# Merges of a three-branch gated sum moved from GpSimd to VectorE in an eight-core Trainium2 encoder layer

## What was changed

VectorE issues the merges itself, each right behind its product: the first merges of tiles 1 to 3 and the second merges of all four tiles, 56 instructions on each core. GpSimd keeps the first merges of tile 0, and its waits on `freed` in front of the weight loads that it issues. The wait for the last feed-forward product of the tile before (`mgT` shares memory with `h2`) moves along to VectorE.

```diff
+        def merge(t, ot):
+            j, n = t["j"], t["n"]
+            u = tf_at[("b2", j, ot)]
+            freed(v, ("b", j, 2, ot))
+            v.tensor_tensor(out=m2T[:, ot, 0:n], in0=m2T[:, ot, 0:n], in1=tf[:, u % 3, 0:n], op=ALU.add).then_inc(s_ma, 1)
+
         def back(t):
...
                 for ot in range(4):
                     product(t, 2, ot)
+                    merge(t, ot)
                     if ot < 2:
                         chunk_columns(ot)
             full_wait(v, ("glu", j, 3))
...
             if j:
                 for ot in range(4, 8):
                     product(t, 2, ot)
+                    merge(t, ot)
+            full_wait(v, ("y", j, 3))
+            if j:
+                full_wait(v, ("gt", j - 1, NFF - 1))
             for ot in range(8):
                 product(t, 0, ot)
+                u = tf_at[("b0", j, ot)]
+                v.wait_ge(s_ma, 8 * j + ot + 1)
+                freed(v, ("b", j, 0, ot))
+                v.tensor_tensor(out=mgT[:, ot, 0:n], in0=m2T[:, ot, 0:n], in1=tf[:, u % 3, 0:n], op=ALU.add).then_inc(s_mg, 1)
...
                     load_last(ot // 2 - 1)
-                po_.tensor_tensor(out=m2T[:, ot, 0:n], in0=m2T[:, ot, 0:n], in1=tf[:, u % 3, 0:n], op=ALU.add).then_inc(s_ma, 1)
+                if j == 0:
+                    po_.tensor_tensor(out=m2T[:, ot, 0:n], in0=m2T[:, ot, 0:n], in1=tf[:, u % 3, 0:n], op=ALU.add).then_inc(s_ma, 1)
             full_wait(po_, ("y", j, 3))
-            if j:
-                full_wait(po_, ("gt", j - 1, NFF - 1))
             for ot in range(8):
-                u = tf_at[("b0", j, ot)]
-                po_.wait_ge(s_ma, 8 * j + ot + 1)
                 freed(po_, ("b", j, 0, ot))
                 if j == NM - 1 and ot in (1, 3, 5):
                     load_last(4 + ot // 2)
-                po_.tensor_tensor(out=mgT[:, ot, 0:n], in0=m2T[:, ot, 0:n], in1=tf[:, u % 3, 0:n], op=ALU.add).then_inc(s_mg, 1)
```

## What the kernel has to compute

```python
h = rmsnorm(x, p['g_pre1'])
z = h @ p['w_in']
...
gates = jax.nn.sigmoid(h @ p['w_gate'] + p['b_gate']).reshape(bsz, L, N_BRANCH, D_MODEL)
merged = (gates[:, :, 0] * (y_ssm @ p['w_br_ssm'])
          + gates[:, :, 1] * (y_pool @ p['w_br_pool'])
          + gates[:, :, 2] * (y_mem @ p['w_br_mem']))
x = x + rmsnorm(merged @ p['w_out'], p['g_post1'])
h2 = rmsnorm(x, p['g_pre2'])
f, conv_new = conv_ffn(h2, conv_buf, p['w_ffn_up'], p['w_dw'], p['b_dw'], p['w_ffn_down'])
x = x + rmsnorm(f, p['g_post2'])
```

## The kernel as it stood

| | before |
|---|---|
| median of 3 runs | 1335.87 us |
| lowest, highest | 1332.18, 1338.06 us |
| profiled execution's time, span of its slowest core | 1333.62, 1332.1 us |
| PE busy | 1180.7 us (89%) |
| DVE (VectorE) busy | 791.7 us (59%) |
| ACT (ScalarE) busy | 574.7 us (43%) |
| POOL (GpSimd) busy | 248.4 us (19%) |
| chain that ended last | PE 69%, DVE 12%, issue 7%, DMA 4%, POOL 4%, ACT 3% |
| L2668, first merge on POOL | 32 instructions, 42.8 us, mean 1344 ns |
| L2678, second merge on POOL | 32 instructions, 41.3 us, mean 1289 ns |
| L2309, product on DVE | 96 instructions, 66.9 us, mean 697 ns |

### One profiled run, no edit

How to read it: one execution, slowest core, us unless ns; L and a number is a source line. 1 busy time by engine, 2 the same in 40 slices (tenths; PEclk the granted TensorE clock), 3 DMA queues, 4 the chain that set the end, 5 groups by cost and what they waited for, 6 DMA issues and landing times.

```text
span 1332.1 us, 28961 instructions; the slowest of 8 cores (1313.0 to 1332.1 us)
## 1 busy us (share of the span) xinstructions
PE 1180.7 (89%) x10400; PEld 933.1 (70%) x10400; DVE 791.7 (59%) x1706; ACT 574.7 (43%) x1208; POOL 248.4 (19%) x337
## 2 busy tenths in 40 slices
PE   4786878859897999999989999999899999779986
PEld 1354657646686887878768887787788777658854
DVE  7847998463235878523558787334686842257723
ACT  4795323512364445334543353345455433253332
POOL 1342720823210100014101100140110002400000
PEclk9997878777798999989989999999899998989998
DMA  9979999852234876653538766634487755957812
GB/s 205 145 111 136 135 169 149 144 148 77 79 96 71 152 126 116 205 169 120 124 63 147 124 113 193 208 112 96 80 148 125 115 170 172 182 96 127 149 23 70
DMA packets 36556, 172.81 MB, mean 130 GB/s; under 512 B 8768, under 2 KB 11712, under 8 KB 22848
## 3 DMA queue, kind: packets, MB, share of 16 engines
q0 software_dynamic: 19424, 96.48, 45.4%
q1 hardware_dynamic: 16992, 74.47, 18.0%
HBM read 258.16 MB, written 22.35 MB: 211 GB/s over the span
## 4 chain that ended last, share of the span: by engine, by line
PE 69%; DVE 12%; issue 7%; DMA 4%; POOL 4%; ACT 3%; DVEq 0%; ACTq 0%; SPq 0%; POOLq 0%
PE ps L586 50%; PE ps L1118 3%; DVE s_arena L2257 2%; PE ps L921 2%; DMA s_wA<-xpre 2%; DVE s_wB L1779 2%; PE ps L919 2%; PE ps L600 2%; DMA s_wA<-wbf 2%; DMA s_arena<-wsrc 1%; PE ps L1030 1%; PE ps L653 1%; POOL s_arena L2543 1%; PE ps L819 1%; DVE s_Pm L1800 1%
## 5 line engine op out<-in xcount | busy, mean ns | idle before, releaser
L586 PE MATMUL ps<-s_arena,s_wA 128*128 128x260 bf16 (+1 forms) x6144 | 740.6, 280 | 23.8 <-DVE s_ymp L2167 4.7
L586 PEld LDWEIGHTS ps<-s_arena,s_wA 128*128 128x128 bf16 x6144 | 604.4, 99 | 134.0 <-issue 31.0
L2309 DVE SCALAR_TENSOR_TENSOR s_arena<-s_arena,ps 128x520 f32<-128x520 f32 (+1 forms) x96 | 66.9, 697 | 181.3 <-PE ps L586 83.7
L1458 ACT ACTIVATE s_arena<-ps,s_hbias 128x520 f32<-128x520 f32 (+1 forms) x96 | 66.5, 696 | 175.5 <-PE ps L586 175.5
L2728 POOL DMA_DIRECT2D s_wA<-wplain x68 | 36.4, 535 | 504.7 <-PE ps L586 466.7
L1653 ACT COPY s_arena<-ps 128x264 f32<-128x264 f32 (+3 forms) x154 | 56.1, 412 | 129.3 <-PE ps L586 118.9
L2668 POOL TENSOR_TENSOR s_arena<-s_arena 128x520 f32<-128x520 f32 (+1 forms) x32 | 42.8, 1344 | 237.4 <-DVE s_arena L2309 237.4
L2442 DVE TENSOR_SCALAR s_arena<-s_arena,s_prm 128x520 f32<-128x520 f32 (+1 forms) x88 | 48.6, 552 | 61.2 <-ACT s_ahist L1657 60.6
L2294 DVE SCALAR_TENSOR_TENSOR s_arena<-s_arena,s_prm,s_rstd 128x520 f32<-128x520 f32 (+1 forms) x48 | 35.9, 758 | 71.3 <-ACT s_rstd L1290 71.3
L2450 DVE SCALAR_TENSOR_TENSOR s_arena<-s_arena,s_prm 128x520 f32<-128x520 f32 (+1 forms) x88 | 75.6, 859 | 0.8 <-DVE s_arena L2445 0.5
L2445 DVE SCALAR_TENSOR_TENSOR s_arena<-s_arena,s_prm 128x520 f32<-128x520 f32 (+1 forms) x88 | 67.2, 764 | 9.6 <-DVE s_arena L2442 0.5
(11 more groups left out here) (291 smaller groups left out, 1624.7 us busy)
## 6 DMA issues: line engine op xcount, KB each, us to landing
s_wA<-wplain POOLq DMA_DIRECT2D x44, 1024.0 KB, 9.4
s_wA<-wbf SPq DMA_DIRECT2D x40, 1024.0 KB, 6.6
s_wA<-wplain POOLq DMA_DIRECT2D x24, 704.0 KB, 6.9
s_wA<-xpre POOLq DMA_DIRECT2D x12, 1024.0 KB, 13.8
wbf<-wsrc POOLq DMA_DIRECT2D x10, 1024.0 KB, 33.0
s_wB<-wbf SPq DMA_DIRECT2D x20, 512.0 KB, 8.1
s_arena<-xT SPq DMA_DIRECT2D x3, 2080.0 KB, 10.2
yT<-s_arena SPq DMA_DIRECT2D x2, 2080.0 KB, 9.2
```

What stands on the lines that cost most here:

```text
L586: ins = pe.matmul(ap[:, hf, 0:hn], lh, rh[:, hf * hn:(hf + 1) * hn], start=kc == 0, stop=kc == kcn - 1)
L1458: ac.activation(out=halves(dst[:, ot % 4, :], t), in_=ap[:, :, 0:t["hn"]], func=AF.Tanh, scale=0.5, bias=hbias[:, br * 8 + ot:br * 8 + ot ...
L2309: v.scalar_tensor_tensor(out=halves(dst, t), in0=halves(gate[:, ot % 4, :], t), scalar=1.0, in1=ap[:, :, 0:hn], op0=ALU.add, op1=ALU.mult) ...
```

## On the chip

Change in run time: -0.4%.

| | before | after |
|---|---|---|
| median of 20 runs each | 1337.65 us | 1330.42 us |
| ratio, 95% interval | | 0.996 [0.9944, 0.9976] |
| profiled execution: slowest core's span | 1332.1 us | 1325.3 us |
| DVE busy | 791.7 us | 829.7 us |
| POOL busy | 248.4 us | 176.4 us |

Six of the 20 runs before and two of those after were slow ones, with one die at a lower clock; they are in the medians and not in the ratio. The change is worth 0.4%, about 5.3 us (interval 3.2 to 7.5 us). That is inside half a per cent, as forecast, but more than the 1.9 us of the sum: even the weak end of the interval is above it.

A forecast was written before the change was run, and what follows sets the result against it. The prediction took TensorE to set the pace where the change acts; three handover gains of about 0.65 us, 1.9 us, off 1335.9 us gave 1334.0 us, with a range of 1329.5 to 1338.5 us.

The forecast's parts named there:

- the 1.9 us of the sum: Whole kernel: gain of 3 times about 0.65 us at the last second merges, taking 1335.9 to 1334.0 us.
- no change by half a per cent: Whole kernel: time stays within half a per cent of before, chance 0.86; faster 0.08.
- the term that the sum was made of: Last second merge of a tile, before row 7's matmul: 0.62 us shorter on VectorE plus handover, about 0.65 us, three times.
- The step that failed: Between last product and row 7's matmul: TensorE's three waits, at most 0.7 us each, 2.0 us together, nearly all go.
- The lengths of the merges: Each moved merge: 0.69 us on VectorE in place of 1.31 us on GpSimd.
- That 39 us of additions fit into VectorE's idle time: Ahead of each product: 56 additions of 0.69 us fit idle stretches of 1.42 to 2.22 us, costing nothing.
- the other side: Ahead of the products: VectorE falls behind, PSUM frees later, half of 39 us on the path, 1355 us; slower 0.06.
- That GpSimd's merges cost nothing where they ran beside TensorE: Per-row work: nothing of the pace waits for GpSimd's merges; only the last second merge of a tile is on the path.
- That the last tile gives nothing: Last tile's output projection: TensorE waits for its weights, 4.7 us, not the merge, so nothing is gained.

## Afterwards

### Why the prediction was right in the verdict and wrong in the sum

**The verdict, no change by half a per cent, held; its sum did not.** The prediction summed to 1.9 us and the change brought 5.3 us (3.2 to 7.5), and in two later comparisons 0.9979 and, with GpSimd kept busy, 0.9976, near 3 us. A gain of 3 to 5 us is real. None of it is shown to be the term that the sum was made of, so that the time fell into the forecast range is luck: a term was counted of which the stages show nothing, and a cause that the prediction didn't name gave a gain of some microseconds.

**Main cause: TensorE's clock in a part of the kernel that the change doesn't touch.** Branch 1 of tile 3 (first tanh of the tile to the first tanh of its next branch) took 34.1 us on six cores before and 29.2 us on two; with the change it took 30.8 us on six cores, and in a second trace on all eight. The matmuls are the same, TensorE is without one for 0.35 us in either, and on core 0 the granted clock was 0.94 with the change against 0.85. Which time comes depends on the moment of arrival to a few tenths of a microsecond. From the first tanh of tile 2 to the first tanh of tile 3 the cores with 34.1 us before needed 258.30 to 258.39 us (five of them; the sixth had a slower tile 2), and the cores with 30.8 us in three traces of the change (one with idle additions on GpSimd) 258.04 to 258.24 us, but for one at 258.35 us. And the moment was set by hand: 0.35 us of inert VectorE work put into the changed kernel ahead of that stage brought it back to 34.1 us and the kernel to 0.9994 of before, that is 3.4 us of the mean span (the span averaged over the cores and runs) given back, from 3.7 below before to 0.3 below it, each with an error near 0.6. 1.05 us of inert work made it 29.2 us at a clock of 1.00, and the kernel 0.9969. So the change won, as far as the gain could be placed, because it brought tile 3 to a better moment, and not because its work was placed better. The Trainium skill, "TensorE: Matmul & The Clock Gate", section "What's actually happening", lists two states of the clock, half rate and full rate. The traces agree, with 0.50 and 1.00 in stretches inside that stage.

**The step that failed: a wait that is gone is not a gain.** The prediction took the 0.7 us of TensorE's idle time at each of three handovers off the end. The waits did go (2.0 us before, none after in tiles 0 to 2). But the stages that begin there, last tanh to first gelu of the feed-forward, summed to 169.3 us before and 169.2 and 169.4 us in two traces of the change; over eleven traces (before, the full change three times, parts of it five times, two with a delay added) they stay between 169.0 and 169.4 us. What one stage keeps, another loses: with the change tile 0's took 56.2 in place of 55.8 us, tile 1's 56.0 and 56.3 in place of 56.5, tile 2's 56.9 in place of 57.0. Taken further, from tile 0's last tanh to tile 3's first, the mean of the cores was 703.9 us before and 704.2, 703.1 and 704.2 us in three traces of the change (errors 0.5 to 0.9): of the 2 us nothing is seen to have come through to tile 3. Where it is lost, it goes to the clock. In tile 0's stage it ran at 0.85 in place of 0.91 (core 0). In tile 2 it can be followed on core 0: the next normalisation began 0.62 us earlier behind the last tanh (913.12 less 893.86 is 19.26 us, 908.97 less 890.33 is 18.64), the one after it only 0.39 us earlier (44.83 and 44.44 us), and the first gelu 0.18 us earlier. On the way the same 16 matmuls took longer, at a granted clock of 0.54 in place of 0.61 (the clock of the whole stage was 0.91 in place of 0.88). ScalarE's and TensorE's timelines, before:

```profile
913.12 0.70 ACT L1288 ACTIVATE s_rstd<-ps,s_epsc 128x528 f32<-128x528 f32 x1
...
938.69 0.70 ACT L1288 ACTIVATE s_rstd<-ps,s_epsc 128x528 f32<-128x528 f32 x1 [0.68 <-PE ps L600]
...
933.10 3.15 PE L586 MATMUL ps<-s_arena,s_wA 128*128 128x260 bf16 x16
```

After:

```profile
908.97 0.70 ACT L1288 ACTIVATE s_rstd<-ps,s_epsc 128x528 f32<-128x528 f32 x1
...
934.77 0.70 ACT L1288 ACTIVATE s_rstd<-ps,s_epsc 128x528 f32<-128x528 f32 x1 [0.68 <-PE ps L600]
...
928.79 3.54 PE L586 MATMUL ps<-s_arena,s_wA 128*128 128x260 bf16 x16
```

TensorE reaches them earlier and runs more of them at the lower clock, 3.54 us in place of 3.15. The test of this step was the kernel with only the last merge of each tile on VectorE: it closes the same gaps and took 0.9997 and 1.0001 of the time before (0.2 and 1.7 us less in the mean span, errors 0.5 and 0.7; together 0.8 less, error 0.4, so that the times alone don't exclude that a part of the 2 us stays).

**The lengths of the merges.** The prediction took 0.69 us for a merge on VectorE and 1.31 us on GpSimd. They were 0.71 and 1.31 us for a row of 528 frames, so this held. The Trainium skill, "GPSIMD Engine Reference", section "Elementwise — side-by-side cycle accounting", has an f32 addition of 2048 columns 1.96 times slower on GpSimd. Here, for 528 columns with bf16 written, 1.31 over 0.71 is 1.85.

**That 39 us of additions fit into VectorE's idle time.** Held: 38.0 us came to it, and in tile 2 it kept 1.41 us idle ahead of each product of branch 0. The forecast of 1355 us for the other side had no sign in any trace.

**That GpSimd's merges cost nothing where they ran beside TensorE.** Held: with GpSimd made to add as much as before on memory that nobody reads, the changed kernel was as fast (0.9976; without that work 0.9979).

**That the last tile gives nothing.** Mostly so: TensorE's wait there is for its weights on seven of eight cores before (4.7 us on the slowest) and on five after (2.2 us on the slowest). On one core before it was for the merge on GpSimd, 2.4 us. It varies from core to core and run to run, and this adds to the scatter.

**What stays open.** Before and the full change differ by 3.4 to 3.7 us in the cores' mean span. Of that the traces, one of before and three of the change, place 1.7 us in branch 1 of tile 3 (32.9 against the mean of 31.6, 30.8 and 31.2), out of 2.1 us in tile 3 with all that follows it (247.5 against a mean of 245.4 us, errors near 1). The rest is not placed by single traces, though the delay of 0.35 us removed nearly all. It is not followed up how the change makes tile 3 come 0.1 to 0.2 us earlier after tile 2's first tanh. Why VectorE paused for 0.35 us in the kernel with the last merge alone, on every core, is not shown; no semaphore explains it. Why the arrival decides the clock was not tried beyond the two delays, and two cores of the kernel with the first merges alone took 34.1 us at 258.22 and 258.24 us, where the full change took 30.8 us: the arrival is not all of it.

### What to carry to other kernels

A wait taken off TensorE is worth what the end of its stage shows, not its own length: measure from one landmark to the next, on all cores, before it is summed. Where TensorE is near its limit and its granted clock moves between two levels, differences of a few tenths of a per cent can be a matter of arrival time; put an inert delay of a few tenths of a microsecond into the faster kernel, and see whether the gain stays, before a change of that size is credited to the work it moved.

### What the runs showed of the hardware

The same stage, branch 1 of tile 3, with the same instructions and the same 0.35 us without a matmul, took 29.2, 30.8, 32.5 or 34.1 us on most cores, in steps of about 1.65 us, with the granted clock 1.00 at the shortest and 0.85 at the longest. In the kernel with the last merge alone (core 0) TensorE was not idle ahead of the falls to half clock: what it did just before the first two was some 3.2 us of small matmuls of about 0.24 us (weights of 128x65 and 64x65). The pattern was the same on all eight cores in three kernels (30.8 us with the full change again, 34.1 us with the second merges alone, 29.2 us with a delay of 1.05 us): there it followed the program, not the core. In others it split, as in the first trace of the full change, with 30.8 us on six cores and 34.1 us on the two that came 0.15 to 0.3 us later. And more work was no slower: the kernel with 1.05 us of useless products on its path had a mean span of 1320.4 us, the full change 1321.3 us, each with an error near 0.5.
